# Splitting the weights of the i and g projections into high and low parts once, and multiplying in fp32r

### What does this kernel compute?

```python
h = rmsnorm(x, norm1) * (1 + sc1) + sh1
u = h @ w_in                                   # 1024 -> 4*512 + 512, float32
q, f_pre, i, g, v = jnp.split(u, [D_A, 2 * D_A, 3 * D_A, 4 * D_A], axis=-1)
o_a, S = hgrn2_mix(q, f_pre, i, g, lb, hgrn_norm, S0)   # i: values, silu(g): output gate
o_b, new_hist = pool_mix(v, hist, start, w_pool, pool_scale)
mix = jnp.concatenate([o_a, o_b], axis=-1) @ w_out
x = x + g1 * mix
h2 = rmsnorm(x, norm2) * (1 + sc2) + sh2
x = x + g2 * moe(h2, w_router, b_router, w_gu, b_gu, w_down, b_down)
```

### Which lines change?

In rounds 1 to 6 the projections i and g no longer read `w_i` and `w_g` in f32. Each is the sum of three fp32r products: high by high, high by low, low by high. In round 0 ScalarE copies the two weights to fp32r (`high_in`), into the memory of `spare`; in round 1 VectorE subtracts these from the raw weights (`low_in`), and the low parts lie where the raw ones lay. In each of rounds 1 to 6 ScalarE copies hT to fp32r (`high_hT`), after the exponential of level 3, and VectorE makes its low part (`low_hT`), in level 4. For the sample a second load brings the raw weights, once the last g projection is done; the loads of the sample's f and q, and the clearing of its A, wait for the same point.

```diff
--- before.py
+++ after.py
@@ -114,10 +114,15 @@
 
         ada_w, fq = keep["ada_w"], keep["fq"]
         w_out, spare = keep["w_out"], keep["spare"]
-        w_v, w_i, w_g = (sb(n, [P, KT, HW]) for n in ("w_v", "w_i", "w_g"))
+        with ExitStack() as split:
+            w_lo = [split.enter_context(nc.sbuf_tensor(n, [P, KT, HW], F32R)) for n in ("w_i_lo", "w_g_lo")]
+        w_i, w_g, w_v = (sb(n, [P, KT, HW]) for n in ("w_i", "w_g", "w_v"))
+        w_hi = [fq[:, 1, part, :, :] for part in range(2)]
         w_pool = sb("w_pool", [P, H, P])
         w_rt = sb("w_rt", [P, KT, E])
 
+        with ExitStack() as split:
+            hT_hi, hT_lo = (split.enter_context(nc.sbuf_tensor(n, [P, KT * P], F32R)) for n in ("hT_hi", "hT_lo"))
         mul1, add1, gate1, mul2, add2 = (sb(n, [P, D]) for n in ("mul1", "add1", "gate1", "mul2", "add2"))
         hnorm = sb("hnorm", [P, HW])
         b_rt = sb("b_rt", [P, E])
@@ -436,10 +441,12 @@
             t, u = TILES - 1, TILES
             for j in range(2):
                 sp.wait_ge(s[f"mod_out{j}"], 16 * use_of(len(PANELS) - 1))
+            sp.wait_ge(s["g_mm"], t + 1)
             sp.dma_start(sample["f"], scratch["fqs"][0]).then_inc(s["fs_in"], 16)
             sp.dma_start(sample["q"], scratch["fqs"][1]).then_inc(s["fs_in"], 16)
-            sp.wait_ge(s["g_mm"], t + 1)
             sp.dma_start(hT[:, 0:KT * NS], scratch["hTs"]).then_inc(s["hT_in"], 16)
+            load_in(w_i, 2, "w_i_in")
+            load_in(w_g, 3, "w_g_in")
 
             def rows_in_s(dst, m):
                 for j in range(NB):
@@ -561,6 +568,16 @@
                     last = pe.matmul(bank[:, :], src[:, kt * P:(kt + 1) * P], w[:, kt, :], start=(kt == 0), stop=(kt == KT - 1))
                 last.then_inc(s[name], 1)
 
+            def rows_split(bank, j, name):
+                for kt in range(KT):
+                    pe.matmul(bank[:, :], hT_hi[:, kt * P:(kt + 1) * P], w_hi[j][:, kt, :], start=(kt == 0), stop=False)
+                pe.wait_ge(s["w_lo"], (j + 1) * KT // 2)
+                for kt in range(KT):
+                    pe.matmul(bank[:, :], hT_hi[:, kt * P:(kt + 1) * P], w_lo[j][:, kt, :], start=False, stop=False)
+                for kt in range(KT):
+                    last = pe.matmul(bank[:, :], hT_lo[:, kt * P:(kt + 1) * P], w_hi[j][:, kt, :], start=False, stop=(kt == KT - 1))
+                last.then_inc(s[name], 1)
+
             def level(t, T, j):
                 base, u = level_of(t, T, LV), of(T)
                 banks = lvl_ps if T == P else lvl_ps_s
@@ -712,7 +729,13 @@
                 project_v(t + 1, hT)
                 transpose_o(t, P)
                 pe.wait_ge(s["pool_y"], t + 1)
-                rows(X2, w_i, hT, "i_mm")
+                if first_tile(t):
+                    rows(X2, w_i, hT, "i_mm")
+                else:
+                    pe.wait_ge(s["w_hi"], KT)
+                    pe.wait_ge(s["hT_hi"], t)
+                    pe.wait_ge(s["hT_lo"], t)
+                    rows_split(X2, 0, "i_mm")
                 if back == 2:
                     pe.wait_ge(s["x1"], t)
                     rank(t - 2, P, X1)
@@ -720,7 +743,10 @@
                     pe.wait_ge(s["oT"], t + 1)
                     route_rows(t - 1, P)
                 pe.wait_ge(s["vx"], t + 2)
-                rows(X3, w_g, hT, "g_mm")
+                if first_tile(t):
+                    rows(X3, w_g, hT, "g_mm")
+                else:
+                    rows_split(X3, 1, "g_mm")
                 if back:
                     pe.wait_ge(s["S"], t + 2)
                     route_logits(t - 1, P)
@@ -792,10 +818,12 @@
             level(t, P, 3)
             project_out(t - 1, 3)
             pe.wait_ge(s["gs"], t + 1)
+            pe.wait_ge(s["w_i_in"], 48)
             project_sample(X3, w_i)
             level(t, P, 4)
             project_out(t - 1, 4)
             turn(X2, "v_mm")
+            pe.wait_ge(s["w_g_in"], 32)
             project_sample(T1, w_g)
             rank(t - 2, P, T0)
             level(t, P, 5)
@@ -943,6 +971,15 @@
                     act.wait_ge(s["fs_in"], 32)
                 act.activation(of(T)["lf"][:, 0:n], of(T)["f"][:, 0:n], ACT.Ln).then_inc(s["lf"], 1)
 
+            def high_in(j):
+                for u in range(KT // 2):
+                    cut = slice(2 * u, 2 * u + 2)
+                    act.activation(w_hi[j][:, cut, :], (w_i, w_g)[j][:, cut, :], ACT.Copy).then_inc(s["w_hi"], 1)
+
+            def high_hT(t):
+                act.wait_ge(s["hT_in"], t * 16 + 16)
+                act.activation(hT_hi[:, :], hT[:, :], ACT.Copy).then_inc(s["hT_hi"], 1)
+
             def decays(t, T):
                 n = H * T
                 act.wait_ge(s["b"], t + 1)
@@ -1024,10 +1061,14 @@
 
                 for i in range(PRE, LV - 1):
                     exps(t, P, i)
+                    if back and i == 3:
+                        high_hT(t)
                     if back == 2 and i == 4:
                         soften(t - 2, P)
                     if first_tile(t) and i in TILE_MOD:
                         store_mod(BEFORE + TILE_MOD.index(i))
+                if first_tile(t):
+                    high_in(0)
                 k_rows(t, P, T0)
                 norm_o(t, P)
                 if back:
@@ -1042,6 +1083,7 @@
                     act.dma_start(h2[:, :], a["norm2"].broadcast_to([P, D])).then_inc(s["rows2"], 16)
                     for dst, m in adds[2:]:
                         load_row(dst, m, "rows2")
+                    high_in(1)
                 keep_v(t + 1)
                 o_cols(t, P)
                 keep_i(t + 1)
@@ -1404,14 +1446,30 @@
                 dve.tensor_copy(line[:, :, 2:3].bitcast(F32), sm[0:T, 8:12].unsqueeze(2))
                 dve.tensor_copy(slots[:, :], slotf[0:T, :]).then_inc(s["slotc"], 1)
 
+            def low_hT(t):
+                dve.wait_ge(s["hT_hi"], t)
+                dve.tensor_tensor(hT_lo[:, :], hT[:, :], hT_hi[:, :].bitcast(F32), ALU.subtract).then_inc(s["hT_lo"], 1)
+
+            def low_in(j, units):
+                dve.wait_ge(s["w_hi"], KT)
+                dve.wait_ge(s["g_mm"], 2)
+                for u in units:
+                    cut = slice(2 * u, 2 * u + 2)
+                    dve.tensor_tensor(w_lo[j][:, cut, :], (w_i, w_g)[j][:, cut, :], w_hi[j][:, cut, :].bitcast(F32), ALU.subtract).then_inc(s["w_lo"], 1)
+
             def tile(t, back):
                 if back == 2:
                     logits(t - 2, P)
                 between = {}
+                if back == 1:
+                    between = {i: (lambda i=i: low_in(0, (i - PRE,)),) for i in range(PRE, PRE + KT // 2)}
+                    between[LV - 2] = (lambda: low_in(1, range(2)),)
+                    between[LV - 1] = (lambda: low_in(1, range(2, KT // 2)),)
                 if back == 2:
                     between[3] = (lambda: choose(t - 2, P),)
                 if back:
-                    between[5] = (lambda: residual(t - 1, 0),)
+                    between[4] = (*between.get(4, ()), lambda: low_hT(t))
+                    between[5] = (*between.get(5, ()), lambda: residual(t - 1, 0))
                 levels(t, between)
                 if back:
                     residual(t - 1, 1)
@@ -1509,8 +1567,9 @@
                 for i, B in enumerate(BLOCKS_S):
                     border(u, T, i, B)
 
+            logits(t - 2, P)
+            dve.wait_ge(s["g_mm"], TILES)
             dve.memset(sample["A"][0:NS, :], 0.0).then_inc(s["cT0"], 1)
-            logits(t - 2, P)
             levels(t, {0: (begin_sample,), 3: (lambda: choose(t - 2, P),), 4: (lambda: weigh(t - 2, P),),
                        5: (lambda: residual(t - 1, 0),), 6: (lambda: place(t - 2, P, T0),), LV - 1: (gate_g_sample,)})
             residual(t - 1, 1)
```

### What does the profiler show before the change?

One profiled execution on the slowest core, in us unless ns is written; L12 is line 12 of the kernel. 1 busy time (PEld: TensorE's weight loads), 2 busy tenths in 40 slices (PEclk: granted clock), 3 DMA queues, 4 the chain that ended last, 5 costly groups with the idle time before them and its releaser, 6 DMA issues.

```text
span 2163.8 us, 38715 instructions
## 1 busy us (share of the span) xinstructions
PE 2046.5 (95%) x11913; PEld 1499.0 (69%) x11947; DVE 1569.3 (73%) x2132; ACT 1287.0 (59%) x1717; POOL 769.2 (36%) x997
## 2 busy tenths in 40 slices
PE   6998999999968999999999999999999999999994
PEld 4896676666646676676676668877676677788562
DVE  4533456666668687787786769988797798898657
ACT  3532344333416676676775667867676786888554
POOL 3225345555723232222242223432243243334124
PEclk8999999999968999999999999999999999999997
DMA  9767611121367788898887779999899899999765
GB/s 348 231 226 256 189 50 49 52 70 46 97 221 296 275 315 291 290 338 310 294 306 243 281 270 382 390 339 365 288 366 347 289 349 333 366 370 392 258 221 182
DMA packets 154531, 572.26 MB, mean 264 GB/s; under 512 B 22560, under 2 KB 41773, under 8 KB 120165
## 3 DMA queue, kind: packets, MB, share of 16 engines
q1 hardware_dynamic: 127405, 511.87, 62.7%
q0 software_dynamic: 25520, 56.53, 10.5%
q10 hardware_dynamic: 1552, 3.13, 0.4%
HBM read 521.36 MB, written 50.29 MB: 264 GB/s over the span
## 4 chain that ended last, share of the span: by engine, by line
PE 58%; issue 4%; ACT 4%; DVE 3%; ACTq 0%; DVEq 0%; DMA 0%; POOLq 0%
PE pg L2242 9%; PE pg L2243 9%; PE pg L2245 9%; PE py L2201 6%; PE py L2177 6%; PE py L2178 5%; PE py L2181 5%; PE pg L2215 3%; ACT hi L2378 3%; PE pt L2172 1%; PE pt L2166 1%; DVE lo L2475 1%; PE pg L2235 1%; PE pt L2187 0%; ACT L2398 0%
## 5 line engine op out<-in xcount | busy, mean ns | idle before, releaser
L2242 PE MATMUL pg<-hi,xs 128*128 128x512 f32 x1056 | 432.9, 410 | 0.0
L2243 PE MATMUL pg<-lo,xs 128*128 128x512 f32 x1056 | 412.5, 391 | 0.0
L2475 DVE TENSOR_TENSOR lo<-spare,hi 128x1024 fp32r<-128x1024 f32 x264 | 306.3, 1221 | 81.5 <-ACT hi L2378 78.6
L2475 DVE TENSOR_TENSOR lo<-w_out,hi 128x1024 fp32r<-128x1024 f32 x272 | 313.8, 1220 | 70.4 <-ACT hi L2378 69.3
L2245 PE MATMUL pg<-hi,xs 128*128 128x512 f32 x1056 | 326.1, 390 | 0.0
L2475 DVE TENSOR_TENSOR lo<-raw,hi 128x1024 fp32r<-128x1024 f32 x264 | 314.0, 1220 | 7.1
L2378 ACT ACTIVATE hi<-w_out 128x1024 fp32r<-128x1024 f32 x272 | 265.5, 1049 | 34.6 <-SPq L2009 27.2
L2378 ACT ACTIVATE hi<-spare 128x1024 fp32r<-128x1024 f32 x264 | 259.2, 1048 | 43.2 <-PE pg L2245 43.2
L2378 ACT ACTIVATE hi<-raw 128x1024 fp32r<-128x1024 f32 x264 | 270.4, 1056 | 23.3 <-PE pg L2245 23.3
L2242 PEld LDWEIGHTS pg<-hi,xs 128*128 128x128 f32 x1056 | 198.5, 188 | 71.6 <-issue 14.1
L2245 PEld LDWEIGHTS pg<-hi,xs 128*128 128x128 f32 x1056 | 198.5, 188 | 42.5
(11 more groups left out here) (486 smaller groups left out, 3571.2 us busy)
## 6 DMA issues: line engine op xcount, KB each, us to landing
w_out<-in_w_gu SPq DMA_DIRECT2D x136, 1024.0 KB, 6.9
spare<-in_w_gu SPq DMA_DIRECT2D x132, 1024.0 KB, 10.2
raw<-in_w_down SPq DMA_DIRECT2D x132, 1024.0 KB
ada_w<-in_w_ada SPq DMA_DIRECT2D x4, 2048.0 KB
spare<-in_w_ada SPq DMA_DIRECT2D x4, 2048.0 KB
moe_rows<-small SPq DMA_DIRECT2D x9, 512.0 KB, 7.0
w_v<-in_w_in SPq DMA_DIRECT2D x2, 2048.0 KB, 17.2
w_i<-in_w_in SPq DMA_DIRECT2D x2, 2048.0 KB
```

The source lines that it names most:

```text
L2242: pe.matmul(pg[u][b][:, :], xs[:, kt, 0, :], wh[:, u, :], start=False, stop=False)
L2243: pe.matmul(pg[u][b][:, :], xs[:, kt, 0, :], wl[:, u, :], start=False, stop=False)
L2475: dve.tensor_tensor(lo[q % RING][:, :, :], grain(q % GRAINS), hi[q % RING][:, :, :].bitcast(F32), ALU.subtract).then_inc(s["lo"], 1)
```

### How fast was the old version?

| what | value |
|---|---|
| time, median of 3 | 2166.18 us |
| the profiled execution: time, span | 2165.37 us, 2163.8 us |
| TensorE busy over the span | 2046.5 us, 95% |
| VectorE, ScalarE, GpSimd busy | 73%, 59%, 36% |
| TensorE busy between 350 and 400 us (rounds of the loop) | 49.66 of 50 us, granted clock 1.00 |
| VectorE, ScalarE, GpSimd busy there | 33.31, 19.13, 26.90 us |
| ScalarE copy 128x1024 f32 to fp32r (L2378) | 1049 ns |
| VectorE subtraction 128x1024 to fp32r (L2475) | 1220 ns |

### Faster or slower?

The edit hardly moved the run time (+0.19%).

The changed kernel takes 2169.15 us (median of 20 runs, 2164.81 to 2171.41), the kernel before 2165.74 us beside it (20 runs): 3.4 us slower, ratio 1.0019 with an interval of 1.0013 to 1.0025. A gain of 5 us was forecast.

What follows compares the result with a forecast made beforehand. TensorE was taken to set the time in the rounds, busy 49.66 of 50 us. The terms, 16.9 - 3.5 - 5 - 1.5 - 1.5 = 5.4 us saved, gave 2161 us, range 2153 to 2169.

Steps and rivals of the forecast that it cites:

- The saving: i and g projections on TensorE, rounds 1 to 6: 5.45 us instead of 6.86, 1.41 us less each, 16.9 us saved.
- The cost in rounds 2 to 6: One ScalarE copy and one VectorE subtraction a round, mostly fitting into idle time: 0.3 us a round, 1.5 us added.
- The way to the other side: Levels in rounds 2 to 6 have no room, so 1.05 and 1.22 us are paid in full: 11.4 us, 2171 us.
- Round 1: Nine more VectorE subtractions of about 1.22 us in the levels, 11 us; TensorE waits about 5 us for the last level.
- The last round: The sample's loads wait for the last g, about 1.5 us added; the two reloaded weights should land before use.
- Round 0: ScalarE's weight copies delay the state product by about 1.3 us and v's copy; g starts about 3.5 us late.

### Why was the prediction wrong?

A round handles one tile of 128 tokens: first eight block levels of small products on TensorE, each fed by VectorE, ScalarE and GpSimd, then the projections of the next tile.

The main cause: **the new products save nearly what was forecast, 16.6 us in rounds 1 to 6, but the block levels of the same rounds get 16.3 us longer. In round 1 that is 7.7 us, most of it from VectorE's eight subtractions of the weights; in rounds 2 to 6 it is 8.6 us, from VectorE's subtraction of hT, and from GpSimd's slot list, which the levels now meet because TensorE is back at them 2.8 us sooner. The first and the last round add 5.5 us.** The levels hang on VectorE and GpSimd; time taken from TensorE's projections comes off a round only as long as these keep up.

- **The saving was nearly right.** It was put at 1.41 us a projection, 16.9 us for twelve. One projection went from 6.86 to 5.58 us, and the part of a loop round outside the levels fell from 28.3 to 25.55 us, 2.75 us a round, 16.6 us with round 1.

- **The cost in rounds 2 to 6 was wrong, and this step turned the sign.** It was put at 0.3 us a round, 1.5 us in all, on the argument that VectorE's subtraction of 1.22 us would mostly fit behind the expert choice. The levels of these rounds became 1.14, 1.54, 1.99, 1.92 and 1.99 us longer, 8.6 us. Two causes share it.
  - The subtraction itself. With it left out in the loop, everything else kept, the levels lost 4.7 us over the five rounds and the kernel was level with the one before (ratio 0.9995). VectorE's place in the queue was looked at, not what the subtraction does to GpSimd: GpSimd's product of the level takes 1.60 us beside it instead of 0.87 us, and TensorE waits 0.84 us for that product. The Trainium skill, "SBUF — State Buffer", section "SBUF: two separate sides", says that VectorE and GpSimd share a pair of memory ports as an exclusive lock, where whichever starts first holds it for its whole instruction; a VectorE operation with two inputs in that memory is among those that block, against a GpSimd operation that reads it. The trace agrees: the subtraction runs from 458.98 to 460.19, the product starts at 459.17, is 0.7 us longer and ends 0.6 us behind the subtraction.
  - A collision that the saving brings about. With every piece of added work in the loop taken out and only the fp32r products kept, rounds 3 to 6 still had levels of 22.2 to 22.65 us instead of 21.6. GpSimd's slot list starts 25.4 us behind the last level of the round before, as it did (25.3 us), while TensorE is back at the levels after 25.6 instead of 28.3 us. So list and gate product end 6.0 instead of 3.2 us into the levels, and in rounds 4 to 6 VectorE's border difference, 0.42 us, takes 2.15 to 2.18. Round 2, which no list precedes, had its 21.57 us with the same fp32r products. With all added work kept but the projections in f32 again, the levels were 22.7 us in all five rounds and the difference 0.42 us: this part belongs to the earlier arrival, not to the work. No term of the sum had it. A kernel with the list moved behind the levels had 22.71 instead of 23.10 us of levels in round 3, but it held VectorE up elsewhere and took 2184.41 us; so how much of the loss another place for the list gives back stays open.
  - ScalarE's copy of hT costs nothing: levels were the same with it and without it.

- **The way to the other side was named with about the right time and half the right reason.** It had 1.05 and 1.22 us paid in full in each loop round, 11.4 us, and 2171 us. What was paid is 8.6 us and the kernel takes 2169.15 us; but ScalarE's 1.05 us cost nothing, and 3.9 us come from the collision when it stands alone. That the time comes so near is partly luck. The chain of levels was already late behind the expert choice, where the subtraction was to fit: TensorE waited 0.34 us there in the kernel before.

- **Round 1 was undersized.** Its added work was put at 5 us of waiting for the last level, and the levels became 7.7 us longer. Without the eight subtractions of the weights they took 21.63 us instead of 28.61, and the whole round 46.79 instead of 53.71. The nine subtractions of 1.22 us were counted; that they are stretched next to GpSimd's products (a pair takes 3.41 us instead of 2.44) was not. About 1.5 us of the longer levels belong to TensorE's clock in this one trace: in four others with the same work the levels took 27.05 or 27.06 us. Here the granted clock was 0.83 over the ten us of the last level and eight products took 2.08 us, in the others it stayed at 1.00 and they took 1.16. Most of that comes back behind the levels, so that the whole round was 53.3 us in three of them, and the added work 7.3 instead of 7.7 us.

- **The last round was wrong in kind.** 1.5 us were put down to the later load of the sample's f and q, and the reloaded weights were said to land in time. The later load cost the levels nothing: with it kept and only the two weight loads left out they took 28.76 us, as before the change. The weights do land in time, but they stand in the way of something else: GpSimd waits for its slot list to land before it takes up the levels. Behind the 4 MB the list's DMAs take 6.1 us from issue to landing instead of 3.1, that wait is 4.93 us instead of 1.2 to 1.3, and the levels are 4.5 us longer. It takes the shorter projections too: with the loads kept and f32 products the levels were 28.75 us, since GpSimd came to the wait 3 us earlier in the levels. Behind the levels the round is 1.4 us shorter, so the net is 3.1 us. The Trainium skill, "DMA: Bandwidth & Descriptors", section "Queues, rings and completion order", says that each DMA engine goes round between its queues packet by packet; the longer landing of a small list beside a large load fits that, though no run here looked at single packets.

- **Round 0 was oversized.** The two copies of the weights on ScalarE were put at 3.5 us and cost 2.4 us.

Put together, the terms were missed by 7.1 us (loop), 2.7 us (round 1), 1.6 us (last round), -1.1 us (round 0) and 0.3 us (the saving), 10.6 us in all: from 5.4 us saved to 5.2 us lost in the trace, 3.4 us between the medians.

### What carries over to other kernels?

TensorE at 99% busy does not say that every microsecond taken from it comes off the round: ask for each engine beside it at what moment its work begins, and whether that moment moves along with TensorE. Work that does not move ends up on top of the next stage. When work is added to VectorE, price it by what it does to GpSimd's operations in the same stretch too, and price it in the stage where it stands, not against the idle time of the round. And a large load put where a small transfer's landing is awaited can cost that wait, even if its own data come in time.

### What did the runs show that was not expected?

- A VectorE difference of 128x256 takes 0.42 us alone, about 0.95 us beside a GpSimd product, and 2.15 to 2.18 us where it starts about 0.4 us into GpSimd's issue of an indirect DMA and a GpSimd product of 1.28 us follows at once; it ends 0.3 us after that product, at 452.92 behind 452.62. Started 0.26 us behind the beginning of such an issue, in round 3, it took its 0.42 us. The lock of the Trainium skill, "SBUF — State Buffer", section "SBUF: two separate sides", which goes to whichever starts first, does not give this by itself: the difference started 0.57 us before the product and still ended behind it. What holds it up from the issue on is not shown.
- A wait of 2 us on TensorE can cost more than itself, and does not always. After a wait of 2.34 us in round 1 of the changed kernel eight products of 128x128 took 2.08 us, and the granted clock of those ten us was 0.83; in four other traces the same wait was followed by a clock of 1.00 and 1.16 us for the eight. With the slot list moved, after a wait of 2.20 us, the granted clock of the following ten us was 0.66, so part of that stretch ran at the lower of the two levels (1.2 instead of 2.4 GHz). After waits of 0.74 and 0.84 us the eight products took 1.15 us. What decides it is not shown.
- The levels of a loop round repeat to about 0.1 us between traces of the same work, while whole executions of the same kernel scatter over 6 us. A cost of 1 us a round can be told from one trace's marks, and hardly from the times.
